# Convolution states kept by channel, seven tables in one transfer, and the last down half in two pieces

## The chip, the cores and the metric

The kernel runs on the 8 cores of one Trainium2 chip, each core with its own eighth of the batch and no exchange between them. The metric is the device time of the slowest core in microseconds (us). The kernel before takes 834.2 us, the median of 3 runs (834.2 to 834.44).

## The reference, cut to what matters

One decoder layer and a final norm. For each core there are 2048 prompt rows (one sequence) and 128 decode rows (16 sequences of 8), each 1024 wide:

```
proj = rmsnorm(x) @ w_in                      # 1024 -> 3584: q, k, v, g, bg, cg, xt of 512 each
o_ret = silu(g) * groupnorm(retention(rotary(q), rotary(k), v, state_ret))
u = cg * xt                                   # short convolution, 3 taps over the rows
ext = concat([conv_state, u])                 # conv_state: the last 2 rows of u, 512 channels
o_conv = bg * sum(conv_w[j] * ext[j:j+L]);  conv_new = ext[L:]
x = x + concat([o_ret, o_conv]) @ w_out
x = x + (silu(h2 @ w_gate) * (h2 @ w_up)) @ w_down        # h2 = rmsnorm(x), 1024 -> 2816 -> 1024
y = rmsnorm(x)                                # returned with the new conv and retention states
```

## The kernel before, in words

The 17 row tiles of 128 rows (tiles 0 to 15 prompt, tile 16 decode) go through two halves. In the mixing half (to about 335 us in the trace) they are taken in five groups, four of four prompt tiles and one of the decode tile. In the feed-forward half the groups are [0-3], [4-7], [8-10], [11-13], [14, 15, 16], gone through twice: passes 0 to 4 use 8 of the 22 blocks of hidden columns, passes 5 to 9 the other 14. The last tile of all is the decode tile, called CLOSING in the code, the third tile of pass 9.

The order of the work is one list, WORK, written out by hand as text (FIRST, MIDDLE, LAST, DRAIN, FIRST_PASS and what `_work` adds). Every engine walks this list in the same order and does its own part of each stage, waiting on semaphores. SyncE (SP) has three readings of it: `at_once`, `soon` (4 entries later) and `later` (10 entries later). Letters that matter: K loads weights by GpSimd's queue, Z takes in the convolution state, Q and C are projections, R and S are retention, V gives out the convolution state, B the output projection, F gate and up, D the down projection, E the final norm's statistics, U the final scaling and the store.

What the change touches:

- **Z**, L525 to L531 and L895. The decode state arrives by row, 32 rows x 512 channels, in a tile that shares memory with `xs`. TensorE turns it with 4 float32 matmuls against the identity (each is recorded as two), into one of the four rotating PSUM banks, and VectorE copies it into `us`, where channels are partitions.
- **V**, L574 to L581 and L973. The new state (`convT`, channels in partitions) is turned back by 4 such matmuls for the decode rows (g = 4, placed in LAST) and 4 for the prompt (g = 3, in DRAIN), copied by VectorE, and stored by SP, which waits for the copy.
- **Tables**, L1222 to L1230. When the second tile is normalised SP issues eight small loads in a row: decay and epsilon tables, the convolution state, two masks, the group norm gain, taps, and a batch selector. Users wait on `decay_in` or `const_in`.
- **State transfers**, L1203 and L1293. `load_state` and its store move 8 batches of one head, 512 KB, as 128 x 8 pieces of 512 B, eight times each way.
- **The end.** Pass 9's D stages have six down halves (3 tiles x 2 halves of 512 columns, 14 matmuls each, L672 to L685). VectorE adds each to `xr` (L1041), ScalarE squares and sums it (L821 to L830), GpSimd adds the sums and raises to -0.5 (L1155 to L1166), VectorE scales by `rstd` and `gfb` in two halves (L1047 to L1054), SP stores each half (L1324 and L1326). Tile 15's scaling (U9, second) stands after the last D in the list.

The banks: every PSUM group takes the next of four in the order of the list (`BANK`), and TensorE waits until the group four before it has been read. The q and k of tiles 4 to 15 are turned by a DMA that SP issues at stage R.x0 (L1248 to L1254), and used by TensorE at stage R.x1 (L596).

```
text += "D%d*2 " % g + "D{0} E{0} D{0} U{0} ".format(g) * (n - 1) + "E%d " % g
...
if n >= 4:
    pe.wait_ge(bank_free[n % 4], n // 4)
```

## Time and profile before

| what | before |
|---|---|
| median of 3 runs | 834.2 us |
| the profiled execution's own time | 835.1 us |
| its span (first to last instruction), slowest core | 833.5 us |
| spans of the 8 cores | 830.3 to 833.5 us |
| TensorE busy, share of the span | 800.2 us, 96% |
| VectorE, ScalarE, GpSimd busy | 372.5, 204.3, 180.5 us |
| mean granted TensorE clock | 0.997 to 0.999 |
| DMA: packets, bytes | 118090, 115.94 MB |

The profiled execution took 1.6 us more than its span, and 0.9 us more than the median of the runs shown. A busy time counts instructions of an engine, and matmuls overlap, so a busy TensorE is not one at its peak.

### The profile page before, as it was taken

The page shows a single profiled execution, that of the slowest core. Times are in us where ns is not written, and L with a number is a line of the kernel's source. Part 1 is how long each engine was busy: PE and PEld are TensorE (multiplying, and loading weights), DVE is VectorE, ACT ScalarE, POOL GpSimd, SP SyncE. Part 2 cuts the span into 40 slices and gives each one's busy share as a digit, 9 for nine tenths or more (in the row PEclk, how much of TensorE's full clock was granted, in tenths as well). Part 3 has the DMA queues.
Part 4 walks back from the last instruction along what each step waited for, and adds up shares of the span by engine and source line. Part 5 has one row for each costly group of instructions (what it writes and reads, how often), then busy time and mean ns, then how long its engine had stood idle before and what let it go on. Part 6 is the DMA issues. An engine that isn't in the chain of part 4 may idle for free.

```text
span 833.5 us, 13704 instructions; the slowest of 8 cores (830.3 to 833.5 us)
## 1 busy us (share of the span) xinstructions
PE 800.2 (96%) x4444; PEld 402.4 (48%) x4444; DVE 372.5 (45%) x704; ACT 204.3 (25%) x440; POOL 180.5 (22%) x291
## 2 busy tenths in 40 slices
PE   6899999899999999999999999999999999999996
PEld 2345545444444544444555554444444465564652
DVE  1635877976884687432322322222411422322323
ACT  4166234234232323121011011111211211211211
POOL 4643254545433443100110100000000100000001
PEclk9999999999999999999999999999999999999998
DMA  8999948668758879998898994650400130400301
GB/s 189 173 182 234 179 102 209 217 145 170 223 127 140 169 201 221 190 198 163 186 175 221 163 179 153 114 177 26 166 12 2 75 101 1 151 2 26 127 1 77
DMA packets 118090, 115.94 MB, mean 139 GB/s; under 512 B 45123, under 2 KB 99907, under 8 KB 118022
## 3 DMA queue, kind: packets, MB, share of 16 engines
q1 hardware_dynamic: 75158, 74.95, 34.1%
q0 software_dynamic: 37968, 26.74, 24.6%
q10 hardware_dynamic: 4896, 13.37, 4.2%
q8 instruction: 39, 0.64, 0.3%
q14 instruction: 29, 0.24, 0.1%
HBM read 95.84 MB, written 35.72 MB: 158 GB/s over the span
## 4 chain that ended last, share of the span: by engine, by line
PE 84%; DVE 4%; DMA 4%; issue 3%; POOL 2%; ACT 1%; DVEq 0%; ACTq 0%; POOLq 0%
PE pb L492 60%; PE pb L683 19%; DMA w_in<-w_in 4%; DVE Ccp L876 1%; PE pT L509 1%; POOL grstd L1105 1%; DVE hb L1033 1%; DVE u L951 1%; PE pS L534 1%; DVE Ccp L873 0%; PE pb L500 0%; PE pb L637 0%; DVE oT L867 0%; ACT junk L696 0%; PE pS L596 0%
## 5 line engine op out<-in xcount | busy, mean ns | idle before, releaser
L492 PE MATMUL pb<-h2T,gu 128*128 128x384 bf16 (+1 forms) x1760 | 326.2, 347 | 0.0
L492 PEld LDWEIGHTS pb<-h2T,gu 128*128 128x128 bf16 x1760 | 172.2, 98 | 151.8
L1039 DVE TENSOR_TENSOR aT<-pb,sgg 128x384 bf16<-128x384 f32 (+1 forms) x110 | 67.2, 611 | 229.6 <-PE pb L492 228.9
L819 ACT ACTIVATE sgg<-pb 128x384 bf16<-128x384 f32 (+1 forms) x110 | 58.6, 532 | 314.5 <-PE pb L492 311.9
L492 PE MATMUL pb<-h1T,w_in 128*128 128x512 bf16 x512 | 117.8, 379 | 3.9 <-ACT v_tok L748 1.9
L683 PE MATMUL pb<-wdnB,aT 128*128 128x512 bf16 x476 | 103.6, 379 | 0.0
L1091 POOL TENSOR_SCALAR ms<-ss 128x1 f32<-128x1 f32 x50 | 12.4, 248 | 389.9 <-ACT junk L696 389.4
L1046 DVE TENSOR_TENSOR xr<-pb,xr 128x512 f32<-128x512 f32 x68 | 47.0, 692 | 107.6 <-PE pb L683 107.6
L492 PE MATMUL pb<-w_in,h1T 128*128 128x512 bf16 x336 | 78.2, 379 | 3.8 <-ACT h1T L738 1.6
L492 PEld LDWEIGHTS pb<-h1T,w_in 128*128 128x128 bf16 x512 | 48.5, 98 | 59.6 <-issue 6.2
L683 PEld LDWEIGHTS pb<-wdnB,aT 128*128 128x128 bf16 x476 | 46.6, 98 | 55.8
L696 ACT ACTIVATE junk<-xr 128x1024 bf16<-128x1024 f32 x35 | 37.0, 1057 | 137.9 <-DVE xr L1046 92.8
L683 PE MATMUL pb<-wdnA,aT 128*128 128x512 bf16 x272 | 59.5, 379 | 0.0
L492 PE MATMUL pb<-w_out,oT 128*128 128x512 bf16 x256 | 59.0, 379 | 0.0
L492 PEld LDWEIGHTS pb<-w_in,h1T 128*128 128x128 bf16 x336 | 32.2, 98 | 42.4 <-issue 5.8
L683 PEld LDWEIGHTS pb<-wdnA,aT 128*128 128x128 bf16 x272 | 26.6, 98 | 31.8
L1135 POOL TENSOR_TENSOR qk_tok<-ra,rm 128x256 bf16<-128x256 f32 x34 | 30.3, 892 | 48.2 <-DVE rm L915 47.6
L492 PEld LDWEIGHTS pb<-w_out,oT 128*128 128x128 bf16 x256 | 24.5, 98 | 28.6 <-issue 0.7
L719 ACT ACTIVATE on<-pO,gnmr,grstd 128x128 bf16<-128x128 f32 x68 | 25.6, 460 | 41.0 <-POOL gnmr L1107 22.1
L1025 DVE TENSOR_TENSOR xr<-pb,xr 128x512 f32<-128x512 f32 x34 | 23.3, 689 | 21.8 <-PE pb L492 21.1
L913 DVE TENSOR_TENSOR ra<-pb,cs_sb 128x512 f32<-128x512 f32 x34 | 23.4, 687 | 19.2 <-PE pb L492 13.4
L1093 POOL TENSOR_TENSOR rstd<-ms,mhalf 128x1 f32<-128x1 f32 x50 | 29.2, 584 | 7.4
(122 smaller groups left out, 591.8 us busy)
## 6 DMA issues: line engine op xcount, KB each, us to landing
xr<-x_s SPq DMA_DIRECT2D x34, 512.0 KB, 6.9
xr<-x SPq DMA_DIRECT2D x19, 512.0 KB, 5.2
x_s<-xr ACTq DMA_DIRECT2D x17, 512.0 KB, 4.4
x_s<-xr SPq DMA_DIRECT2D x17, 512.0 KB, 3.6
y<-xr SPq DMA_DIRECT2D x16, 512.0 KB, 2.9
xin<-x SPq DMA_DIRECT2D x14, 512.0 KB, 5.5
gu<-w_gate POOLq DMA_DIRECT2D x11, 512.0 KB, 8.8
gu<-w_up POOLq DMA_DIRECT2D x11, 512.0 KB, 13.5
```

Source lines behind the costliest of these rows:

```text
L492: ins = pe.matmul(bk[:, 0:N], lhsT=lhsT, rhs=rhs, start=(i == 0), stop=(i == len(chunks) - 1))
L683: ins = pe.matmul(bk[:, :], lhsT=aT[:, a_slot(g, fc), s * 128:(s + 1) * 128], rhs=wd[:, fc - f0, half * 512:(half + 1) * 512], start=(fc = ...
L696: act.activation(out=junk[:, :], in_=src, func=AF.Square, scale=1.0 / 32.0, accum_out=ss[:, c:c + 1]).then_inc(sq_done[kind], 1)
L719: ins = act.activation(out=on[:, h * 128:(h + 1) * 128], in_=pO[:, h, :], func=AF.Identity, scale=grstd[:, h:h + 1], bias=gnmr[:, h:h + 1])
L819: act.activation(out=sgg[n % 2][:, 0:N], in_=bk[:, 0:N], func=AF.Silu).then_inc(free_sem(("f", g, fc, 0)), 1)
L913: dve.tensor_tensor(out=ra[i % 2][:, :].rearrange("p (h t d) -> p h t d", h=4, t=2), in0=ps4, in1=cos, op=ALU.mult)
L1025: dve.tensor_tensor(out=part, in0=bk[:, :], in1=part, op=ALU.add).then_inc(free_sem(("o", t, half)), 1)
L1039: dve.tensor_tensor(out=aT[:, a_slot(g, fc), 0:N], in0=bk[:, 0:N], in1=sgg[FO[g, fc] % 2][:, 0:N], op=ALU.mult).then_inc(free_sem(("f", g, ...
L1046: dve.tensor_tensor(out=part, in0=bk[:, :], in1=part, op=ALU.add).then_inc(free_sem(("d", g, s, half)), 1)
L1091: mark(pool.tensor_scalar(out=ms[:, c:c + 1], in0=ss[:, c:c + 1], scalar1=EPS, scalar2=None, op0=ALU.add))
L1093: pool.tensor_tensor(out=rstd[:, c:c + 1], in0=ms[:, c:c + 1], in1=mhalf[:, 0:1], op=ALU.pow).then_inc(rs_done[kind], 1)
L1135: pool.tensor_tensor(out=dst[:, :, 0, :], in0=ra4[:, :, 0, :], in1=rm4[:, :, 0, :], op=ALU.subtract)
```

## The change

The host hands over and takes back the convolution states as [128 channels, 4, rows], so Z becomes one VectorE copy from the loaded tile and V a store straight from `convT` or the new `convP`; three groups leave the bank order. The seven tables become one tensor of 424 columns (1696 B a partition), loaded by one DMA with one semaphore. The retention states are laid out so that a partition's 4 KB are contiguous in HBM in both directions, and `retp` likewise (2 KB). At the end the last down half is two pieces of 256 columns; VectorE multiplies each by `gfb` into `xr3` as soon as it is added; ScalarE squares three parts, scales the second half of `xr3` by `rstd` and stores it by its own queue, while VectorE scales the first half and SP stores it. Tile 15's scaling moves ahead of the last half.

```diff
-        text += "D%d*2 " % g + "D{0} E{0} D{0} U{0} ".format(g) * (n - 1) + "E%d " % g
-    text += "U9"
+        if g < 9:
+            text += "D%d*2 " % g + "D{0} E{0} D{0} U{0} ".format(g) * (n - 1) + "E%d " % g
+    text += "D9*3 E9 D9 U9 D9 E9 U9 D9*2 E9 U9"
...
+def dcols(g, s, part):
+    if g == 9 and s == 2:
+        return (slice(0, 512), slice(512, 768), slice(768, 1024))[part]
+    return slice(part * 512, (part + 1) * 512)
...
 tensor:
-                elif stage == "Z":
-                    pe.wait_ge(sc_in, 16)
-                    bk, done = bank_for("z")
-                    for cc in range(4):
-                        ins = pe.matmul(bk[:, cc * 32:(cc + 1) * 32], lhsT=sc_tok[0:32, cc, :], rhs=identf[0:32, 0:32], ...)
...
-                elif stage == "V":
-                    pe.wait_ge(convT_done, 1 if g == 4 else 2)
-                    for cc in range(4):
-                        ins = pe.matmul(bk[0:nr, cc * 128:(cc + 1) * 128], lhsT=convT[:, cc, 0:nr], rhs=identf[:, :], ...)
...
 scalar, stage E of CLOSING: three parts instead of two; new stage:
+                elif stage == "U" and T[k] == CLOSING:
+                    act.wait_ge(last_done, 2)
+                    act.wait_ge(rs_done[2], NT)
+                    act.activation(out=xr[3][:, 512:1024], in_=xr[3][:, 512:1024], func=AF.Copy,
+                                   scale=rstd[:, c:c + 1]).then_inc(last_done, 1)
+                    act.wait_ge(last_done, 3)
+                    act.dma_start(out=y_d[CLOSING * 128:(CLOSING + 1) * 128, 512:1024], in_=xr[3][:, 512:1024]).then_inc(y_out[3], 16)
...
 vector, Z:
-                    bk = filled(dve, "z")
-                    dve.tensor_copy(out=us[:, :, 0:2], in_=bk[:, 0:128]...)
+                    dve.wait_ge(sc_in, 16)
+                    dve.wait_ge(tab_in, 16)
+                    mark(dve.tensor_copy(out=us[:, :, 0:2], in_=convT[:, :, :]...))
 vector, V (both copies of 512 columns) removed; the prompt's state goes to convP
 vector, D of the last half:
+                    if g == 9 and s == 2 and half:
+                        drained(dve, ("d", g, s, half))
+                        dve.tensor_tensor(out=xr[3][:, c], in0=part, in1=gfb[:, c], op=ALU.mult).then_inc(last_done, 1)
...
 gpsimd, closing: a third wait and addition before the power
+                    pool.wait_ge(sq_done[2], NT + 2)
+                    mark(pool.tensor_tensor(out=ms[:, c:c + 1], in0=ms[:, c:c + 1], in1=ss[:, 3 * NT + 1:3 * NT + 2], op=ALU.add))
...
 sync:
-                        for dst, src in ((sig[:, :, :], sig_d), (geps[:, :, :], geps_d)):
-                            sp.dma_start(out=dst, in_=src).then_inc(decay_in, 16)
-                        sp.dma_start(out=sc_tok[0:32, :, :], in_=sc_d.rearrange("b (c n) -> b c n", c=4)).then_inc(sc_in, 16)
-                        for dst, src in ((maskp[:, :], maskp_d), (masks[:, :], masks_d), (gngT[:, :], gngT_d),
-                                         (cwT[:, :, :], cwT_d), (m1c[:, :], m1_d)):
-                            sp.dma_start(out=dst, in_=src).then_inc(const_in, 16)
+                        sp.dma_start(out=tab[:, :], in_=tab_d).then_inc(tab_in, 16)
+                        sp.dma_start(out=convT[:, :, :], in_=sc_d).then_inc(sc_in, 16)
...
-                sp.dma_start(out=Rf[it % 2][:, :, :], in_=sr_d[b0:b0 + HB, h, :, :].rearrange("b d v -> d b v"))
+                sp.dma_start(out=Rf[it % 2][:, :, :], in_=sr_d[h, it % 2])
...
                 elif stage == "V":
-                    drained(sp, ("v", g))
+                    sp.wait_ge(convT_done, 1 if g == 4 else 2)
```

## Rows read from the trace of the kernel before

**Rows 1.** Windows, 334 to 544 us: busy PE, PEld, DVE, ACT, POOL, clock, DMA share, GB/s

```profile
334.00:544.00 210.00, 210.00 (x1069) 104.47 (x1068) 61.94 (x92) 29.14 (x54) 18.57 (x25) 1.00 0.89 175
```

**Rows 2.** Table of cores, core 3 (core 1 is the profiled one)

```profile
core 3: 833.2 us, clock 0.998
```

**Rows 3.** Timeline of TensorE around stage Z: start, us, instructions

```profile
48.90 1.07 PE L529 MATMUL pb<-identf,xs 32*128 32x32 f32 x8
49.90 1.90 PE L492 MATMUL pb<-w_in,h1s 128*128 128x512 bf16 x8
```

**Rows 4.** Line 579, both V stages: duration min/median/max ns, first and last start

```profile
L579 PE MATMUL pb<-identf,convT x16: 271/272/297, 277.2 to 333.2; 128*32 128x128 f32 x8, 128*2 128x128 f32 x8
```

**Rows 5.** Timeline of TensorE, the wait for the weights of BC

```profile
56.75 1.89 PE L492 MATMUL pb<-h1T,w_in 128*128 128x512 bf16 x8 [1.49 <-DMA w_in<-w_in]
```

**Rows 6.** DMA queues from 26 to 40 us: packets, MB, share of 16 engines

```profile
q1 hardware_dynamic: 836, 0.22, 12.6%
```

**Rows 7.** SP's timeline, two issues of the qkT transpose on core 1

```profile
195.22 1.22 SPq L1253 DMA_TRANSPOSE qkT<-qk_tok  x1
...
275.35 1.22 SPq L1253 DMA_TRANSPOSE qkT<-qk_tok  x1
```

**Rows 8.** TensorE's use of those two transposes on core 1, in its timeline

```profile
201.19 0.39 PE L596 MATMUL pS<-qkT 128*128 128x128 bf16 x4
...
283.34 0.39 PE L596 MATMUL pS<-qkT 128*128 128x128 bf16 x4
```

**Rows 9.** Core 3: issue of the second of them, and its use

```profile
273.75 1.73 SPq L1253 DMA_TRANSPOSE qkT<-qk_tok  x1
...
283.33 0.38 PE L596 MATMUL pS<-qkT 128*128 128x128 bf16 x4 [1.44 <-DMA qkT<-qk_tok]
```

**Rows 10.** DMA issues: us to landing of that transpose, core 1, then core 3

```profile
qkT<-qk_tok SPq DMA_TRANSPOSE x1, 6.5
...
qkT<-qk_tok SPq DMA_TRANSPOSE x1, 9.3
```

**Rows 11.** Timeline of the end, from 825 us

```profile
825.62 0.69 DVE L1046 TENSOR_TENSOR xr<-pb,xr 128x512 f32<-128x512 f32 x1 [2.33 <-PE pb L683]
826.23 1.28 DVE L1053 SCALAR_TENSOR_TENSOR xr<-xr,rstd,gfb_sb 128x1024 f32<-128x1024 f32 x1
826.41 0.63 ACT L829 ACTIVATE junk<-xr 128x512 bf16<-128x512 f32 x1 [2.19 <-DVE xr L1046]
...
827.28 0.28 POOL L1163 TENSOR_TENSOR ms<-ms,ss 128x1 f32<-128x1 f32 x1 [2.68 <-ACT junk L829]
...
827.70 0.57 POOL L1165 TENSOR_TENSOR rstd<-ms,mhalf 128x1 f32<-128x1 f32 x1
828.37 1.42 DVE L1053 SCALAR_TENSOR_TENSOR xr<-xr,rstd,gfb_sb 128x512 f32<-128x512 f32 x2 [0.86 <-POOL rstd L1165]
829.19 0.33 SPq L1324 DMA_DIRECT2D y<-xr  x1
829.86 0.33 SPq L1326 DMA_DIRECT2D y<-xr  x1
```

**Rows 12.** DMA issues, us to landing: the first and the second half of the last tile

```profile
y<-xr SPq DMA_DIRECT2D x1, 256.0 KB, 2.5
...
y<-xr SPq DMA_DIRECT2D x1, 256.0 KB, 2.9
```

**Rows 13.** Groups by form: a 128-column addition on DVE, a 1024-column square on ACT

```profile
L1006 DVE TENSOR_TENSOR xs<-pb,xs 128x128 f32<-128x128 f32 x4 | 1.2, 292 | 0.5 <-DVE bnag L858 0.5
...
L696 ACT ACTIVATE junk<-xr 128x1024 bf16<-128x1024 f32 x35 | 37.0, 1057 | 137.9 <-DVE xr L1046 92.8 <-DVE xr L1025 45.1
```

**Rows 14.** Timeline of TensorE: 32 matmuls of 128 columns, each with its weight load

```profile
100.88 1.95 PE L500 MATMUL pb<-h1s,w_in 128*128 128x128 bf16 x32
```

**Rows 15.** Timeline: GpSimd's addition of epsilon under a VectorE instruction

```profile
14.47 1.28 DVE L893 SCALAR_TENSOR_TENSOR hb<-xin,rstd,g1b_sb 128x1024 bf16<-128x1024 f32 x1 [4.59 <-POOL rstd L1093]
14.60 1.24 POOL L1091 TENSOR_SCALAR ms<-ss 128x1 f32<-128x1 f32 x1 [0.30 <-ACT junk L696]
```

More of the change, by code:

```diff
@@ L315, in build_program @@
             cs = sb(mix, "cs_sb", [NT, 2, 64])
[L316 to L317 removed]
+            tab = sb(mix, "tab_sb", [sum(TABLE.values())])
             ra = [sb(mix, "ra%d" % i, [512]) for i in range(2)]
@@ L524, in tensor_program @@
                     turn(("x", T[k]), 8, lambda a: hb0[:, a * 128:(a + 1) * 128])
-                elif stage == "Z":
-                    pe.wait_ge(sc_in, 16)
-                    bk, done = bank_for("z")
-                    for cc in range(4):
-                        ins = pe.matmul(bk[:, cc * 32:(cc + 1) * 32], lhsT=sc_tok[0:32, cc, :], rhs=identf[0:32, 0:32],
-                                        start=True, stop=True)
-                    ins.then_inc(done, 1)
                 elif stage == "s":
@@ L676, in tensor_program @@
                     wd = wdnA if g < 5 else wdnB
+                    part = dcols(g, s, half)
                     if g in (0, 5):
@@ L682, in tensor_program @@
                             drained(pe, ("f", g, max(fc, f1 - 3), 1))
-                        ins = pe.matmul(bk[:, :], lhsT=aT[:, a_slot(g, fc), s * 128:(s + 1) * 128],
-                                        rhs=wd[:, fc - f0, half * 512:(half + 1) * 512], start=(fc == f0), stop=(fc == f1 - 1))
+                        ins = pe.matmul(bk[:, 0:part.stop - part.start], lhsT=aT[:, a_slot(g, fc), s * 128:(s + 1) * 128],
+                                        rhs=wd[:, fc - f0, part], start=(fc == f0), stop=(fc == f1 - 1))
                     ins.then_inc(done, 1)
@@ L824, in scalar_program @@
                         act.wait_ge(*prior.pop())
-                        for half in range(2):
+                        for half in range(3):
                             drained(act, ("d", g, k, half))
-                            part = slice(half * 512, (half + 1) * 512)
-                            c = 2 * NT + t if half == 0 else 3 * NT
+                            part = dcols(g, k, half)
+                            c = 2 * NT + t if half == 0 else 3 * NT + half - 1
                             act.activation(out=junk[:, part], in_=xr[k][:, part], func=AF.Square, scale=1.0 / 32.0,
@@ L1044, in vector_program @@
                     dve.wait_ge(xb_in[s], 16 * IO[g, s])
-                    part = xr[s][:, half * 512:(half + 1) * 512]
-                    dve.tensor_tensor(out=part, in0=bk[:, :], in1=part, op=ALU.add).then_inc(free_sem(("d", g, s, half)), 1)
+                    c = dcols(g, s, half)
+                    part = xr[s][:, c]
+                    dve.tensor_tensor(out=part, in0=bk[:, 0:c.stop - c.start], in1=part, op=ALU.add
+                                      ).then_inc(free_sem(("d", g, s, half)), 1)
+                    if g == 9 and s == 2 and half:
+                        drained(dve, ("d", g, s, half))
+                        dve.tensor_tensor(out=xr[3][:, c], in0=part, in1=gfb[:, c], op=ALU.mult).then_inc(last_done, 1)
                 elif stage == "U":
@@ L1051, in vector_program @@
                     c = 2 * NT + t
-                    for part in (slice(0, 512), slice(512, 1024)) if t == CLOSING else (slice(0, 1024),):
-                        dve.scalar_tensor_tensor(out=xr[k][:, part], in0=xr[k][:, part], scalar=rstd[:, c:c + 1],
-                                                 in1=gfb[:, part], op0=ALU.mult, op1=ALU.mult).then_inc(y_done, 1)
+                    part = slice(0, 1024)
+                    if t == CLOSING:
+                        part = slice(0, 512)
+                    dve.scalar_tensor_tensor(out=xr[k][:, part], in0=xr[k][:, part], scalar=rstd[:, c:c + 1],
+                                             in1=gfb[:, part], op0=ALU.mult, op1=ALU.mult).then_inc(y_done, 1)
         def gpsimd_program(pool):
@@ L1348, in sync_program @@
             for s in range(4):
-                sp.wait_ge(y_out[s], 16 * (sum(s < len(T) for T in FFN) + int(s == FFN[-1].index(CLOSING))))
+                sp.wait_ge(y_out[s], 16 * (sum(s < len(T) for T in FFN) + int(s == 3)))
             for q in (cvp_out, cvs_out, rp_out):
@@ L1399 @@
     y_sample = np.concatenate([R[c]["y"][SEQ:].reshape(DEC_PER, DEC_SEQ, D) for c in range(NCORES)], 0)
[L1400 to L1402 removed]
+    convp = np.stack([R[c]["convp"].transpose(2, 1, 0).reshape(2, CW) for c in range(NCORES)], 0)[None]
+    retp = np.stack([R[c]["retp"].transpose(1, 0, 2) for c in range(NCORES)], 0)[None]
+    convs = np.concatenate([R[c]["convs"].transpose(2, 1, 0).reshape(DEC_PER, 2, CW) for c in range(NCORES)], 0)[None]
     back = np.argsort(HALVES)
[L1404 removed]
+    rets = np.concatenate([R[c]["rets"].transpose(1, 3, 0, 2, 4).reshape(DEC_PER, H, HD, HD)[back]
+                           for c in range(NCORES)], 0)[None]
     return (y_prompt.astype(np.float32), y_sample.astype(np.float32), convp.astype(np.float32),
```

118 lines of the change are left out of this document (44 added, 74 removed).

## The prediction

> **What bounds the kernel now.** I read the windows first. Between 334 and 544 us TensorE is busy for all of 210.00 us, while no other engine passes a third [rows 1]; the feed-forward half goes on so until its last matmul. So whatever moves TensorE's arrival at the feed-forward half moves the end by as much, as long as no transfer is then late. Second, the table of cores: the spans run from 830.3 to 833.5 us and the slowest decides; core 1 is at 833.5 us and core 3 at 833.2 us [rows 2]. TensorE's waits tell them apart from the rest. Core 1 loses 1.49 us at the weights of block BC [rows 5], core 3 loses 1.44 us at a q and k transpose made by DMA [rows 9]. Third, the timeline of the end: after the last matmul there is a chain of one instruction on each engine in turn, and then a store [rows 11]. The change touches TensorE's work, the DMA stream of the start, and this chain, so these three are costed.
>
> The profiled execution took 835.1 us against a median of 834.2 us, 0.9 us more. I work out differences on its trace and take them from the median.
>
> **TensorE's turns.** Z is 8 recorded matmuls that start at 48.90 us, and the next work starts at 49.90 us, so Z holds the engine for 1.00 us [rows 3]. The 16 of V have the same duration, 272 ns [rows 4], 8 in each of two stages, so they hold it for 1.0 us each. Together 3.0 us go. What follows each stage on TensorE was waiting for nothing, so the time moves forward unless a transfer stops it further on. There are two such places.
>
> First, Z is ahead of the BC weights. On core 1 TensorE reaches them 1.49 us early already [rows 5]; without Z it would be 2.5 us early, and there Z's microsecond is worth nothing by itself. It is worth what the transfer gains (next part). On cores that don't wait there it is worth up to 1.0 us.
>
> Second, the V of the decode rows lies at 277 us, between SP's issue of a q and k transpose at 275.35 us and its use at 283.34 us [rows 7, 8]. That is 8.0 us, of which 1.0 is V. The transpose landed after 6.5 us on core 1 and 9.3 us on core 3 [rows 10]. On core 3 the use came 9.58 us after the issue, 1.44 of them waiting [rows 9], so up to 8.1 us cost nothing. Without V this falls to 7.1 us. Core 1 stays inside it; core 3 waits 2.4 us instead of 1.4 and gains nothing from the removal. What makes the transpose late is the load of the first feed-forward weights by GpSimd's queue at the same time, which the change leaves. So for the slowest core I take V at 277 us as worth 0 to 1.0 us. The V at 332 us has only TensorE-bound work after it, and is worth 1.0.
>
> Removing three keys from the rotating banks leaves every distance of four as it was, except for the four groups after each, which wait for one group fewer. VectorE loses two copies of 512 columns, near 277 and 333 us, where TensorE doesn't wait for it: nothing.
>
> **The tables and states.** SP issued its eight small loads in the seven microseconds before 26 us. In the 14 us after that its queue moved 836 packets of 0.22 MB in 12.6% of 16 engines, beside the weight stream [rows 6]. 12.6% of 14 x 16 us is 28.2 us of engine time, 34 ns a packet. Eight loads of up to 128 rows become two, some 770 packets fewer, 48 for each engine, so 48 x 34 ns = 1.6 us that the weight stream could have back before BC. The low end is 0 (short packets fit between the weight queue's), the high end 2.9 us, at twice the time for a packet, 60 ns, and it can't be more than core 1 can use, 2.5 us. I take 1.6 us for core 1, because that price is from the same stretch, and 1.0 us, Z's own, for cores that wait for nothing there. The Trainium skill, DMA: Bandwidth & Descriptors, section Bandwidth, puts the floor of a 4 KB load at 64 packets of about 10.5 ns; an estimate by that page would be 48 x 10.5 ns = 0.5 us, and core 1 would then gain 0.5 us at BC in place of 1.6. Rows 6 speak for the larger one.
>
> ScalarE, VectorE and GpSimd wait for the one table instead of two semaphores; it is issued where the first of the small loads was, and one load lands no later than the last of seven, so nothing. The state transfers go from 512 B to 4 KB pieces. TensorE never waits for them on any core, so what they save is worth nothing on the path. SP's waits on V's copies go, and its queue is never the last to arrive. The prompt's convolution state leaves in 128 pieces of 32 B; only a later weight load of GpSimd's and SP's last wait need it, and both come tens of microseconds after it.
>
> **The end.** The half that is split costs TensorE the same: 32 matmuls of 128 columns with their weight loads took 1.95 us, 61 ns each [rows 14], below the 108 ns of a 256-column one (an addition of 0.69 us after 2.33 us of waiting makes 3.02 us for 14 matmuls of 512 columns [rows 11], halved), so a load hides under each. The last piece's addition: 692 ns for 512 columns and 292 ns for 128 [rows 11, 13] make 0.43 us for 256, so 0.26 less. Its square: 1057 ns for 1024 columns and 630 ns for 512 [rows 11, 13] make 0.42, so 0.21 less. GpSimd's sum and power stay as they are after it, since the second of three additions is done while TensorE works on the last piece. So `rstd` comes at 827.80 instead of 828.27 us.
>
> Before, VectorE scaled the halves one after the other and SP issued at 829.19 and 829.86 us [rows 11]. After, VectorE's half is issued at 828.7 and ScalarE's, at the 0.63 us of its square [rows 11], at 828.6 us. The last issue is 1.15 us earlier. But both transfers now start together. They landed 2.5 and 2.9 us after their issues [rows 12], that is 1.07 us apart, and this is 0.4 us more than the issues stood apart: they ran one behind the other. Two at once therefore end about 0.5 to 0.7 us after a single one would. From 828.7 + 2.5 + 0.65 = 831.9 us, and with some of the 2.9 as fixed completion 832.1 us, against 832.76 us. I take 0.7 us; the ends are 0.3 (nothing but the shorter add and square, less a slip) and 1.3 us (no collision).
>
> Tile 15's scaling, 1.28 us, was off the path behind the last addition [rows 11]; now it must fit between two. Counting back from 825.62 in steps of 3.02 and 1.51 us, it starts near 823.2 us and ends near 824.5, just after the first piece is ready at 824.1. Addition, VectorE's own semaphore and the multiplication by `gfb` fill until 825.5 us, 0.1 us before the last piece. A slip of 0.1 to 0.2 us is inside the low end.
>
> A VectorE instruction with two SBUF inputs stopped GpSimd once: adding epsilon took 1.24 us under a 1.28 us scaling [rows 15], against 0.28 us for an addition as small [rows 11]. The new multiplication of the last piece is such an instruction and ends near 826.7 us, 0.1 us ahead of GpSimd's addition at 826.8. The Trainium skill, SBUF — State Buffer, section Who interferes with whom, says that of two such instructions the later one fully blocks for the whole of the other, the issue order deciding. Should VectorE run late, `rstd` would be late by the rest of one multiplication, at most 0.4 us, and the end would gain 0.3 instead of 0.7 us.
>
> **Sum.** For a core that no transfer stops: 1.0 + 1.0 + 1.0 + 0.7 = 3.7 us. Core 1: 1.6 + 1.0 + 1.0 + 0.7 = 4.3 us, to a span of 829.2. Core 3: 1.0 + 0 + 1.0 + 0.7 = 2.7 us, to 830.5. The slowest is then core 3: 833.5 to 830.5, 3.0 us less. Another execution has other cores late, but with eight of them one usually is; I take 3.2 us off the median of 834.2: **831.0 us**.
>
> **Rivals.**
> 1. Nothing is swallowed, and fewer packets shorten the start on all cores. 3.7 us, up to 5.2 with 1.6 for 0: 829.0 to 830.3 us. For it: only 1 of 8 cores waited for that transpose. Against: six other cores never wait at BC in full, so they can't gain from the stream. Chance 0.19.
> 2. The stream isn't shorter and Z's microsecond is lost at BC too, and the end gives 0.3: 1.0 + 0.3 to 1.0 + 1.0 + 0.3, so 831.7 to 832.5 us. For it: two more cores wait at BC, for less than a microsecond. Against: rows 6. Chance 0.17.
> 3. It doesn't do what it says: the turns lie in front of waits on every slowest core, so that only the end moves, and a late `rstd` takes most of that. 0.3 less to 1.0 more: 833.9 us, within 832.6 to 835.8. For it: two places shown above. Against: the V at 332 us has no transfer behind it. Chance 0.08.
> 4. Slower: 4 KB pieces hold each DMA engine longer, and the transposes of q and k, short pieces on the same queue, come late. Place: the nine between 104 and 260 us. The tightest is issued at 195.22 and used at 201.19 us [rows 7, 8], 6.0 us, and one beside a weight load took 6.5 us [rows 10]. Price: 1.44 us each, as on core 3 [rows 9], on five of them is 7.2 us, less 3.2: 838.2 us. It decides once landings pass 6 us. Against: the bytes are the same and the packets fewer. Chance 0.05.
>
> The forecast keeps 0.51, from 830.3 to 831.6 us. Within 0.2% of 834.2 us, about what a measurement of this kernel can tell from no change, means 832.5 to 835.9 us. Faster: 0.51 + 0.19 + 0.17 = 0.87; same 0.08; slower 0.05. The range takes in the forecast and the first two rivals with their bounds: 829.0 to 832.5 us.
>
> **What would show it.** No matmul of lines 529 and 579 in the trace after; BC's weights land 1.6 us earlier on core 1, or the wait there is longer; the first F work after the last mixing reached 3 us earlier on a free core and about 2 on one that waits at the qkT transpose after 275 us; both last stores issued within 0.2 us of each other, 3.1 us after the start of the last addition instead of 4.24 us, and landing within some 0.6 us of each other. The forecast is wrong if VectorE or GpSimd, not a transfer, ends a new wait of TensorE, or if the last addition to the end stays at 7.9 us.

## The result, and the profile after

The changed kernel took 831.59 us (median of 6 runs, 830.53 to 832.57), the kernel before 834.73 us (6 runs, 834.2 to 835.78). The ratio is 0.9959, with a 95% interval of 0.9947 to 0.9971: 3.1 us less, where 3.2 us were forecast. Measured again among the experiments the ratio was 0.9966 (0.9953 to 0.9979). Executions in which the cores of one die ran throughout at a lower granted clock, and which took over 1.5% longer, are in none of the ratios and means below.

The profiled execution took 832.57 us, the longest of the six, with a span of 831.0 us, against 835.1 us and 833.5 us before. The table of cores of the changed kernel, to be set beside [rows 2]:

```profile
core 0: 831.0 us, clock 0.995
core 1: 827.4 us, clock 0.998
core 2: 829.3 us, clock 0.997
core 3: 827.5 us, clock 0.998
core 4: 827.5 us, clock 0.998
core 5: 830.2 us, clock 0.996
core 6: 829.2 us, clock 0.998
core 7: 827.7 us, clock 0.998
```

The two slowest cores, 0 and 5, are those with the lowest mean granted clock. This was not in the prediction, and the timeline of TensorE on core 0, at the place of [rows 5], shows what it is:

```profile
50.97 1.89 PE L492 MATMUL pb<-w_in,h1T 128*128 128x512 bf16 x8
55.11 3.22 PE L492 MATMUL pb<-h1T,w_in 128*128 128x512 bf16 x8 [2.25 <-DMA w_in<-w_in]
58.13 0.63 PE L581 MATMUL pS<-qkT 128*128 128x128 bf16 x4
```

The same place on core 6 of the same execution:

```profile
50.98 1.89 PE L492 MATMUL pb<-w_in,h1T 128*128 128x512 bf16 x8
54.25 1.89 PE L492 MATMUL pb<-h1T,w_in 128*128 128x512 bf16 x8 [1.38 <-DMA w_in<-w_in]
55.97 0.39 PE L581 MATMUL pS<-qkT 128*128 128x128 bf16 x4
```

Both reach the weights of block BC (the part of `w_in` that gives `cg`) before they have landed. Core 6 waits 1.38 us and goes on at the pace it had. Core 0 waits 2.25 us, and then its eight matmuls take 3.22 us instead of 1.89. From the start of these matmuls to the turn of q and k behind them (line 509) it is 6.02 us on core 0 and 4.34 on core 6, 1.68 us more for the same work. The windows of core 0 (busy PE, clock, DMA share, GB/s) put this on the clock:

```profile
50.90:52.80 1.90, 1.90 (x10) 1.00 1.18 163
55.10:58.20 3.10, 3.09 (x9) 0.56 1.14 159
58.20:61.20 3.00, 3.00 (x27) 0.88 1.21 176
61.80:70.00 8.20, 8.01 (x52) 1.00 1.09 207
```

The granted clock is 1.00 (2.4 GHz) before the wait, 0.56 behind it, which is mostly its lower level of 1.2 GHz, and 1.00 again from 61.8 us. So here a wait of 2.25 us cost 3.9 us. Core 5 has the same after a wait of 2.27 us for `h1T`, at 27.32 us, which no part of the change touches. In the kernel before, core 5 waited 2.25 us at that same place and went on at a clock of 1.00. The fall does not follow every such wait.

This explains the profiled execution and not the median. In the other five executions the slowest core ends between 829.0 and 830.8 us with a mean clock of 0.997 to 0.999; what held it there is not shown, as they have no trace.

The waits at BC before were 0.81, 1.49 and 0.45 us on cores 0, 1 and 2, 0.34 us on the mean of eight. After the change they are 2.25, 0.31, 1.54, 0.51, 1.38 and 1.37 us on cores 0, 1, 2, 4, 6 and 7, 0.92 us on the mean. BC's weights landed at 54.5 us before and 53.8 us after (means of eight cores): 0.7 us earlier, not 1.6. (On core 1, which the prediction names, it is 56.5 to 53.2 us, but the cores of one execution differ by as much.) The matmuls of [rows 3, 4] are gone.

At the second place of the prediction, the use of the transpose issued near 275 us, the profiled execution has waits on cores 0 and 5 alone, 0.22 and 0.89 us, with landings 7.0 and 7.7 us after the issue. Core 5, TensorE's timeline, beside [rows 9]:

```profile
281.86 0.38 PE L581 MATMUL pS<-qkT 128*128 128x128 bf16 x4 [0.89 <-DMA qkT<-qk_tok]
```

The other traced execution of the changed kernel (`e8_after_again`, below) has no wait above 0.21 us there.

The end, from its timeline on core 0, beside [rows 11]:

```profile
824.05 0.42 DVE L1033 TENSOR_TENSOR xr<-pb,xr 128x256 f32<-128x256 f32 x1 [0.31 <-PE pb L669]
824.57 0.42 ACT L815 ACTIVATE junk<-xr 128x256 bf16<-128x256 f32 x1 [0.76 <-DVE xr L1033]
824.58 0.42 DVE L1037 TENSOR_TENSOR xr<-xr,gfb_sb 128x256 f32<-128x256 f32 x1
824.90 0.19 ACT L815 ACTIVATION_READ_ACCUMULATOR junk<-xr 128x1 f32 x1
825.51 0.19 POOL L1159 TENSOR_TENSOR ms<-ms,ss 128x1 f32<-128x1 f32 x1 [1.36 <-ACT junk L815]
825.85 0.57 POOL L1161 TENSOR_TENSOR rstd<-ms,mhalf 128x1 f32<-128x1 f32 x1
826.51 0.72 ACT L824 ACTIVATE xr<-xr,rstd 128x512 f32<-128x512 f32 x1 [1.43 <-POOL rstd L1161]
826.52 0.75 DVE L1046 SCALAR_TENSOR_TENSOR xr<-xr,rstd,gfb_sb 128x512 f32<-128x512 f32 x1 [1.51 <-POOL rstd L1161]
827.31 0.37 ACTq L827 DMA_DIRECT2D y<-xr  x1
827.34 0.33 SPq L1314 DMA_DIRECT2D y<-xr  x1
```

The same two stores in the DMA issues, with the time from issue to landing, beside [rows 12]:

```profile
y<-xr ACTq DMA_DIRECT2D x1, 256.0 KB, 3.0
y<-xr SPq DMA_DIRECT2D x1, 256.0 KB, 2.8
```

The two stores are issued 0.03 us apart, the later one 3.29 us after the last addition began (4.23 before), and land within 0.2 us of each other. The pieces are as costed: addition, square and multiplication take 0.42 us each. From the last addition to the power it is 1.80 us, where 1.61 was worked out and 2.08 stood before.

### The profile page after: what moved, and what is told of

It reads as the page before. It is cut to its first block, busy times and chain, and to the rows that moved or that the text cites. A ratio compares the mean times of both kernels' runs of the same rounds, so it can differ in the third digit from the quotient of the medians.

```text
span 831.0 us, 13628 instructions; the slowest of 8 cores (827.4 to 831.0 us)
## 1 busy us (share of the span) xinstructions
PE 794.8 (96%) x4380; PEld 401.8 (48%) x4434; DVE 370.9 (45%) x704; ACT 205.6 (25%) x443; POOL 180.6 (22%) x292
## 4 chain that ended last, share of the span: by engine, by line
PE 84%; DMA 4%; DVE 4%; issue 3%; POOL 2%; ACT 1%; ACTq 0%; DVEq 0%; POOLq 0%; SPq 0%
PE pb L492 61%; PE pb L669 19%; DMA w_in<-w_in 4%; DVE Ccp L870 1%; PE pT L509 1%; POOL grstd L1098 1%; DVE hb L1019 1%; DVE u L945 1%; PE pS L527 1%; DVE Ccp L867 0%; PE pb L500 0%; PE pb L622 0%; DMA xin<-x 0%; ACT junk L682 0%; DVE oT L861 0%
## 5 line engine op out<-in xcount | busy, mean ns | idle before, releaser
L669 PE MATMUL pb<-wdnB,aT 128*128 128x512 bf16 (+1 forms) x478 | 102.1, 373 | 0.6
L1033 DVE TENSOR_TENSOR xr<-pb,xr 128x512 f32<-128x512 f32 (+1 forms) x69 | 47.2, 684 | 105.5 <-PE pb L669 105.5
L1011 DVE TENSOR_TENSOR xr<-pb,xr 128x512 f32<-128x512 f32 x34 | 23.3, 689 | 22.7 <-PE pb L492 21.2
```

The lines of the kernel that those rows point to most:

```text
L669: ins = pe.matmul(bk[:, 0:part.stop - part.start], lhsT=aT[:, a_slot(g, fc), s * 128:(s + 1) * 128], rhs=wd[:, fc - f0, part], start=(fc = ...
L1011: dve.tensor_tensor(out=part, in0=bk[:, :], in1=part, op=ALU.add).then_inc(free_sem(("o", t, half)), 1)
L1033: dve.tensor_tensor(out=part, in0=bk[:, 0:c.stop - c.start], in1=part, op=ALU.add).then_inc(free_sem(("d", g, s, half)), 1)
```

## Experiments

All were timed beside the kernel before. Since one late core decides a run's time, I also give the **mean span**: the mean over the eight cores and all compared runs, as its difference to the same number of the kernel before in the same session, a set of runs timed together (831.9 us in the first two sessions, 833.2 us in the last two), with a 95% interval. It tells parts of half a microsecond apart, and the time of the slowest core doesn't. For the changed kernel it was -3.14 us (+-0.19) in the second session. (The 3.48 us that one expectation below names sets the six executions of the result against the kernel before of another session.)

### The four parts alone

Each is the kernel before with one part of the change's diff and nothing else. `e1_turns`, the convolution states by channel:

```diff
-                elif stage == "Z":
-                    pe.wait_ge(sc_in, 16)
...
-                elif stage == "V":
...
+                    mark(dve.tensor_copy(out=us[:, :, 0:2], in_=convT[:, :, :].rearrange("p c (b j) -> p (c b) j", j=2)))
...
+                        sp.dma_start(out=convT[:, :, :], in_=sc_d).then_inc(sc_in, 16)
```

> The kernel before with the convolution states by channel alone (Z and both V off TensorE). Theory 'swallowed': the two V stages count 1.0 us each on a free core, Z's 1.0 us is lost at the wait for the BC weights on most cores, so the slowest core gains 1.0 to 2.0 us. Theory 'full': three turns of 1.0 us each, 3.0 us less, about 831.7 where before has 834.7.

Measured: ratio 0.9991 (0.9980 to 1.0002), mean span -1.35 us (+-0.27). The slowest core gained 0.5 us, less than either theory gave. `e2_table`, the seven tables as one:

```diff
-                        for dst, src in ((sig[:, :, :], sig_d), (geps[:, :, :], geps_d)):
...
+                        sp.dma_start(out=tab[:, :], in_=tab_d).then_inc(tab_in, 16)
```

> The kernel before with the seven tables as one transfer alone. Theory 'packets' (34 ns each, 48 per engine): the BC weights land 1.6 us earlier, cores that wait there gain up to 1.5 us, the slowest 0.5 to 1.5 us. Rival 'hidden': short packets fit between the weight queue's, BC lands within 0.5 us of before, 0 to 0.3 us.

Measured: 0.9989 (0.9978 to 1.0000), -0.57 us (+-0.19). In its trace BC's weights landed at 54.1 us (mean of eight cores), 0.3 us earlier than before and not 1.6, so the rival was right about the landing; but the gain is above its 0.3 us. `e3_tail`, the end:

```diff
+    text += "D9*3 E9 D9 U9 D9 E9 U9 D9*2 E9 U9"
...
+                elif stage == "U" and T[k] == CLOSING:
```

> The kernel before with the new end alone (256-column pieces, scaling on two engines, two queues). Both theories: from the start of the last addition to the end of the span 6.9 to 7.0 us instead of 7.9, so 0.9 to 1.0 us less. If the gain of the changed kernel comes from the turns and tables only, this one is within 0.3 us of before.

Measured: 0.9992 (0.9983 to 1.0002), -0.44 us (+-0.18). From the last addition to the end it is 6.97 us (mean of eight cores), as expected; but the 7.9 us set against it were core 1's alone. The mean before was 7.53, so there were 0.6 us to gain and not 0.9. `e4_states`, the retention states in 4 KB pieces:

```diff
-                sp.dma_start(out=Rf[it % 2][:, :, :], in_=sr_d[b0:b0 + HB, h, :, :].rearrange("b d v -> d b v")
+                sp.dma_start(out=Rf[it % 2][:, :, :], in_=sr_d[h, it % 2]).then_inc(rf_in[it % 2], 16)
```

> The kernel before with the retention states in 4 KB pieces alone. Theory: TensorE never waits for them, so within 0.3 us of before. Rival: they free the DMA engines between 87 and 254 us so that a q and k transpose late on some cores lands earlier, 0.5 to 1.5 us less on the slowest core.

Measured: 0.9996 (0.9987 to 1.0006), 0.00 us (+-0.21). The states are worth nothing either way, which also ends the rival in which they make the transposes late.

The three others add up to 2.4 us, not 3.1. The turns fall short by most: 3.0 us of TensorE's work gone, 1.35 us gained. The waits for BC account for most of the difference. In `e1_turns` they are 1.78 to 3.53 us on seven cores, 2.05 us on the mean of eight against 0.34 before: 3.0 - 1.7 = 1.3 us. That the sum meets the 1.35 us so well is in part luck: the waits are of one execution, three of whose cores also lost some 1.7 us each to the clock, and its own mean span (831.0 us) is only 0.7 us below the traced one before (831.7). Core 1 of `e1_turns`, TensorE's timeline:

```profile
51.44 1.89 PE L486 MATMUL pb<-w_in,h1T 128*128 128x512 bf16 x8
56.86 2.82 PE L486 MATMUL pb<-h1T,w_in 128*128 128x512 bf16 x8 [3.53 <-DMA w_in<-w_in]
```

and its windows (as above):

```profile
50.00:56.80 6.80, 3.33 (x16) 1.00 1.17 158
56.80:64.00 7.20, 7.14 (x44) 0.76 1.16 158
```

Here too the clock is down behind the wait, and a mean clock of 0.996 or less is found on 31% of the cores' runs, against 8% in the kernel before. That is the likely reason why the slowest core gained only 0.5 us of the 1.35; no run tests it. Of V's two microseconds little was lost: in this trace no core waits 0.8 us or more for the transpose that is used at 283 us. V was not put back by itself.

### Two parts together, and Z put back

`e5_turns_table` has the turns and the tables; `e6_z_kept` is the changed kernel with Z's four matmuls kept on TensorE, in their PSUM bank and with a small VectorE copy out of it, though nothing of it is used:

```diff
+                elif stage == "Z":
+                    bk, done = bank_for("z")
+                    for cc in range(4):
+                        ins = pe.matmul(bk[:, cc * 32:(cc + 1) * 32], lhsT=identf[0:32, :], rhs=identf[0:32, 0:32],
+                                        start=True, stop=True)
+                    ins.then_inc(done, 1)
```

> The kernel before with two parts of the change together: the convolution states by channel (no stage Z, no V) and the tables as one transfer; the end and the retention states stay as before. Alone the turns took 1.35 us off the mean span of the cores and the table 0.57 us. If the two are worth what each is alone, the mean falls by 1.9 us (to 830.0). If Z's microsecond only counts once the BC weights land earlier (each covers for the other), it falls by 2.6 to 3.0 us (to 829.0 to 829.3), which with the 0.44 us of the end is the whole 3.48 us of the change; and the share of core runs at a clock of 0.996 or less, 31% in the turns alone, goes down to 15% or less. The rival, that the retention states are needed as well, would leave it at 1.9 us.

> The changed kernel with Z's eight passes kept on TensorE (four small products with a bank taken and given back, 8 passes, as long as before) though nothing reads them. If Z's microsecond is swallowed by the wait for the BC weights, as the three cores that wait 1.4 to 2.3 us there say, the mean of the cores stays within 0.3 us of the changed kernel (828.4 to 828.7) and the clock falls after that wait get rarer. If it counts in full, the mean goes up by 0.9 to 1.0 us (829.4). Between them, if five of eight cores wait there by 0.3 to 2.3 us, about half: 0.4 to 0.6 us.

> The changed kernel, nothing altered, so that the other three and it are measured on one chip beside the kernel before. Both theories: 0.9959 of the kernel before, within 0.9945 to 0.9972; the mean of the cores 828.4, within 0.3 us.

Measured: `e8_after_again`, the changed kernel unaltered, -3.14 us and 0.9966 (mean span 828.8 us, 0.4 above the 828.4 expected). `e5_turns_table` -2.60 us (+-0.23), ratio 0.9972 (0.9962 to 0.9982): 0.7 us more than the two alone, and with the end's 0.44 us this is the whole without the states.

The landing of BC's weights shows how each covers for the other (means of eight cores, one execution each): 54.5 us before, 54.1 with the table alone, 55.3 with the turns alone, 53.9 with both. The waits for them were 0.34, 0.35, 2.05 and 0.95 us. So the turns need the table twice: they bring TensorE to BC earlier, and alone they also let BC land later. Three traces with the start of the kernel before agree within 0.1 us on the landing, five with the changed start in the first two sessions within 0.2 us. Clocks of 0.996 or less went from 31% to 12% of the cores' runs.

`e6_z_kept` -2.63 us (+-0.25), ratio 0.9989 (0.9979 to 0.9998): Z is worth 0.5 us of its 1.0 on the mean. Its waits for BC are 0.24 and 1.04 us on two cores, 0.16 us on the mean, against 0.99 us in `e8_after_again`; that is 0.83 us less waiting for 1.0 us more work. That leaves 0.17 us of the 0.5; the rest lies further on, where this execution has a wait of 0.57 us on the mean that `e8_after_again` has not. By the metric itself, the slowest core, Z costs more than its own length: 833.8 us against 831.7, and the intervals of the two ratios only touch, at 0.9979. Core 3 of `e6_z_kept`, TensorE's timeline:

```profile
283.98 0.58 PE L589 MATMUL pS<-qkT 128*128 128x128 bf16 x4 [2.16 <-DMA qkT<-qk_tok]
```

and its windows from there:

```profile
270.00:281.70 11.70, 11.36 (x68) 1.00 1.06 123
283.90:288.50 4.60, 4.52 (x17) 0.63 0.77 238
```

Cores 3 and 4 waited 2.16 and 2.21 us for the transpose of [rows 9], and both had the clock down behind it (windows of 8 us: 0.79). They are the slowest of that run, at 833.8 and 832.3 us, where the others end between 827.7 and 830.2. This contradicts my expectation that the falls would get rarer with Z kept: they were on 17% of the cores' runs against 4%. Whether the late transposes come from Z or are of this execution is not settled by one trace, and neither is what made the slowest core lose 2.0 us.

### What a packet costs

`e9_packets` loads the same table in 8 slices with one DMA:

```diff
-    tab_d = din("tab", [128, sum(TABLE.values())])
+    tab_d = din("tab", [8, 128, sum(TABLE.values()) // 8])
...
-                        sp.dma_start(out=tab[:, :], in_=tab_d)
+                        sp.dma_start(out=tab[:, :].rearrange("p (a w) -> p a w", a=8), in_=tab_d.rearrange("a p w -> p a w"))
```

> The changed kernel with the one table laid out in 8 slices, so that its one transfer is 1024 pieces of 212 B instead of 128 of 1.7 KB: 896 more packets, 56 for each DMA engine, of the same bytes and issued at the same place. This prices a packet in the stretch ahead of the BC weights. At the prediction's 34 ns they land 56 x 34 = 1.9 us later (55.7 against a mean of 53.8 us over the cores of the changed kernel) and the mean span rises by 1.6 to 1.9 us. If a packet costs 5 to 10 ns there, as the 929 packets fewer of the change and its 0.6 us suggest, they land 0.3 to 0.6 us later and the mean span rises by 0.2 to 0.5 us.

Measured: 0.9984 (0.9969 to 0.9999), -1.93 us (+-0.39). That is 1.2 us worse than `e11_no_gfb` below (-3.15 us, same session), which is the changed kernel up to the end; the changed kernel itself was not run in the last two sessions. BC's weights landed at 55.5 us against its 54.4 us, means of eight cores: 1.1 us for 56 packets on each engine, 19 ns each. The 53.8 us of the expectation can't be the base: in the last two sessions three traces with the changed start have 54.4 to 54.5 us. So the price is between the two numbers of the expectation (whose 929 packets are those of `e2_table`; the change took 796 away). Not all of the 1.2 us is the packets' own: four cores also wait 1.31 to 2.60 us at 284 to 286 us for the late transpose, as in `e6_z_kept`. The DMA queues from 26 to 40 us on core 1 show why 34 ns was too much; after the change and in `e9_packets`, beside 836 packets and 12.6% in [rows 6]:

```profile
q1 hardware_dynamic: 259, 0.23, 6.3%
```

```profile
q1 hardware_dynamic: 1048, 0.26, 14.9%
```

The change took 577 packets away in this stretch and 6.3 points of 224 us, 14.1 us: 24 ns for each small packet that went. The 34 ns were the mean over all packets of the queue, and those that stay are larger (54 ns each). Nor is a packet's time all lost to the other queue: before, the two queues' shares were 99.5% and 12.6%, over 100% together.

The price is not one number either. For each packet on an engine it is 19 ns here, 14 ns from the kernel before to the changed one, 28 ns from `e1_turns` to `e5_turns_table` (807 packets fewer on core 1, 1.4 us), and 5 ns from the kernel before to `e2_table` (929 fewer, 0.3 us).

### The order of the work

If the waits cost what they show, work that needs no new weights should go in front of them. `e7_g_first` moves a G block ahead of the first C block:

```diff
-         "Q0 R0.10 Z4 Q4 G0 X1 Q0 R0.03 K0 C0 R0.11 G0 X1 Y1 R0.12 Y1 R0.20 C0 G0 P1 R0.21 G0 R0.13 X1 R0.04 C0 P1 G4 "
+         "Q0 R0.10 Z4 Q4 G0 X1 Q0 R0.03 K0 G0 C0 R0.11 X1 Y1 R0.12 Y1 R0.20 C0 G0 P1 R0.21 G0 R0.13 X1 R0.04 C0 P1 G4 "
```

> The changed kernel with one block of a G stage (eight 512 column matmuls, 1.73 us, whose weights have long been there) moved ahead of the first block of C, which is the one that waits for the BC weights. Nothing is added. If those waits (2.25, 1.54, 1.38, 1.37, 0.51 and 0.31 us on six cores of the profiled run, 0.92 us on the mean) cost what they show, the first use of the weights comes 1.73 us later, the waits fall to 0.5 us on one core and none elsewhere, and the mean of the cores falls by 0.7 to 0.9 us (to 827.6); where the fall of the clock behind the wait goes as well, the slowest core falls by 1 to 1.5 us, to 829. The rival: the wait is only put off, to the X weights or to a transfer behind them in the same queue; then nothing changes, within 0.2 us.

Measured: 0.9967 (0.9954 to 0.9980), -2.88 us (+-0.25): nothing gained, 0.26 us lost against `e8_after_again`. The waits for BC are gone on all cores, and each core has this one instead:

```profile
57.98 0.22 PE L591 MATMUL pO<-v_tok,ST 128*128 128x128 bf16 x1 [1.26 <-DVE ST L972]
```

The moved block had stood between the scores and their use, and covered VectorE's work on them. 1.26 us for 0.99 us is 0.27 us worse, which is what was measured within its interval. `e10_g_first_c_moved` keeps that cover and moves a C block up instead:

```diff
-         "Q0 R0.10 Z4 Q4 G0 X1 Q0 R0.03 K0 C0 R0.11 G0 X1 Y1 R0.12 Y1 R0.20 C0 G0 P1 R0.21 G0 R0.13 X1 R0.04 C0 P1 G4 "
-         "R0.22 C0*3 X1 R0.30 Y1 R0.31 R0.14 C0 R0.23 C0*3 R0.32 C0 R0.24 P1 R0.33 Y1 C0 P1 ")
+         "Q0 R0.10 Z4 Q4 G0 X1 Q0 R0.03 K0 G0 C0 R0.11 G0 X1 Y1 R0.12 Y1 R0.20 C0 C0 P1 R0.21 G0 R0.13 X1 R0.04 C0 P1 G4 "
+         "R0.22 C0*2 X1 R0.30 Y1 R0.31 R0.14 C0 R0.23 C0*3 R0.32 C0 R0.24 P1 R0.33 Y1 C0 P1 ")
```

> As the earlier run with a G block ahead of the first block of C, but the G block is not taken from behind the first scores: those keep their cover, and a block of C moves up one place to where the later G block was. In the earlier run every core waited 1.26 us there for VectorE's scores, in place of the 0.99 us on the mean that they had waited for the BC weights. If that is all that went wrong, the mean span falls by 0.9 to 1.0 us below the changed kernel (828.8 to 827.9) and the slowest by 1 us. The rival: the moved block of C comes before its weights or its groups' buffers are ready, and the wait turns up there (63 to 67 us): within 0.3 us of the changed kernel.

Measured: 0.9955 (0.9937 to 0.9973), -4.47 us (+-0.29) on the mean span, 1.3 us more than `e11_no_gfb`, the stand-in for the changed kernel in that session; but the time of the slowest core is the same (0.9957 for `e11_no_gfb`). The mean gained more than the 0.9 to 1.0 us expected, and for another reason: TensorE's waits between 50 and 110 us add up to 4.25 us on the mean against 6.01 in `e11_no_gfb`, 1.8 us less. Of this 0.6 us is at BC and 2.0 us is in two waits at 90 and 104 us at which the move was not aimed; a longer wait at 78 us takes 1.1 us of it back. Both expectations also missed the place of the new wait, at 78 us. Core 6, TensorE's timeline:

```profile
74.55 0.61 PE L509 MATMUL pT<-identb,qk_tok 128*128 128x128 bf16 x8
78.13 0.38 PE L581 MATMUL pS<-qkT 128*128 128x128 bf16 x4 [2.97 <-ACT qkT L758]
```

and ScalarE's on the same core:

```profile
75.83 1.06 ACT L682 ACTIVATE junk<-xin 128x1024 bf16<-128x1024 f32 x1 [3.60 <-DMA xin<-x]
76.79 0.19 ACT L682 ACTIVATION_READ_ACCUMULATOR junk<-xin 128x1 f32 x1
76.88 1.00 ACT L758 ACTIVATE qkT<-pT 128x1024 bf16<-128x1024 bf16 x1
```

The copy of q and k that TensorE needs stands behind a square on ScalarE, and that square waits for a load of `x`. All cores wait 1.85 to 2.97 us there, 2.49 on the mean, against 1.37 us in the changed kernel, and on seven of eight the clock is down behind it. The last version sends the copy first:

```diff
-         "R0.22 C0*2 X1 R0.30 Y1 R0.31 R0.14 C0 R0.23 C0*3 R0.32 C0 R0.24 P1 R0.33 Y1 C0 P1 ")
+         "R0.22 C0 R0.30 X1 Y1 C0 R0.31 R0.14 C0 R0.23 C0*3 R0.32 C0 R0.24 P1 R0.33 Y1 C0 P1 ")
```

> The version of the run before last (a G block ahead of the first C block, one C block moved up) with one more move in the written order: the turn of q and k of tile 3 (R0.30) goes ahead of the square of the next tile (X1), and one block of C from before it goes behind it. There ScalarE's copy of the turned q and k stood behind that square, which waited 3.60 us for the load of x (issued at 65.5, there at 75.8 us), so that TensorE waited 2.97 us at 78 us on core 6 and 2.49 us on the mean of the cores, with its clock down behind it on seven of eight. If that order is the cause, the wait at 76 to 78 us is under 0.5 us on every core, the clock stays up there, and the mean span falls by 1 to 2 us more, to 0.9925 to 0.9935 of the kernel before. The rival: the waits behind it, for oT at 91 us and v_tok at 105 us, grow by what is saved (they had shrunk from 1.36 and 1.88 us to 0 and 0.8 us), so the mean gains under 0.5 us. Of the slowest core both say less, since a late transpose at 283 us (2.93 and 2.20 us waited on two cores) swallows what comes before it: ratio 0.993 to 0.9955.

Measured: 0.9944 (0.9929 to 0.9959), -4.96 us (+-0.38). The wait at 78 us is gone, as is the 1.37 us that even the kernel before had there, and the clock stays up there. But core 6 now shows:

```profile
74.01 0.39 PE L581 MATMUL pS<-qkT 128*128 128x128 bf16 x4
...
85.30 1.89 PE L492 MATMUL pb<-h1T,w_in 128*128 128x512 bf16 x8 [1.16 <-DVE u L945]
88.55 3.61 PE L492 MATMUL pb<-w_in,h1T 128*128 128x512 bf16 x16 [1.36 <-DVE oT L963]
```

VectorE ends two waits behind it, on every core: 1.16 us that is new, and 1.36 us that had gone. The wait for `v_tok` near 103 us is back too, 1.93 us on the mean against 1.15. So the rival was right about what comes back. The mean gained 0.5 us and not 1 to 2, from another session and with intervals of 0.3 and 0.4 us, so the 0.5 itself is not certain. On the mean this version beats both kernels, by 1.8 us over `e11_no_gfb` (-4.96 against -3.15, sessions with like kernels before: 833.1 and 833.2 us). By the slowest core the intervals of 0.9944 and 0.9957 overlap.

### GpSimd's late addition

In the timeline of the end GpSimd's third addition starts at 825.51 us, 0.42 us after ScalarE's sum is read (824.90 + 0.19). Elsewhere this takes 0.14 to 0.16 us. `e11_no_gfb` takes away the VectorE instruction beside it, and so leaves `gfb` out of the last 256 columns of the last tile:

```diff
-                        dve.tensor_tensor(out=xr[3][:, c], in0=part, in1=gfb[:, c], op=ALU.mult).then_inc(last_done, 1)
+                        if half == 1:
+                            dve.tensor_tensor(out=xr[3][:, c], in0=part, in1=gfb[:, c], op=ALU.mult).then_inc(last_done, 1)
+                        else:
+                            dve.tensor_copy(out=xr[3][:, 768:772], in_=part[:, 0:4]).then_inc(last_done, 1)
```

> The changed kernel without one VectorE instruction of the end: the multiplication by gfb of the last 256 columns is replaced by a copy of 4 columns, so gfb is left out of those columns of the last tile. In the changed kernel GpSimd's third addition starts 0.42 us after ScalarE's sum has been read, against 0.14 to 0.16 us for the same handover elsewhere, and just when that multiplication (0.42 us) ends. If GpSimd is held up by it (shared port), the addition comes 0.25 to 0.28 us earlier: from the last addition to the power 1.52 to 1.55 us instead of 1.80, and the mean span falls by 0.2 to 0.3 us. If not, the power stays at 1.80 us, and only VectorE's own scaling could move.

Measured: 0.9957 (0.9937 to 0.9977), -3.15 us (+-0.39), and the addition is as late. Core 1:

```profile
823.70 0.42 ACT L815 ACTIVATE junk<-xr 128x256 bf16<-128x256 f32 x1 [0.76 <-DVE xr L1033]
823.71 0.17 DVE L1040 COPY xr<-xr 128x4 f32<-128x4 f32 x1
824.02 0.18 ACT L815 ACTIVATION_READ_ACCUMULATOR junk<-xr 128x1 f32 x1
824.65 0.19 POOL L1162 TENSOR_TENSOR ms<-ms,ss 128x1 f32<-128x1 f32 x1 [1.37 <-ACT junk L815]
```

With VectorE idle from 823.88 us the addition still starts 0.45 us after the read, and from the last addition to the power it is 1.80 or 1.81 us on all eight cores. So it isn't this VectorE instruction. What holds it stays open.

## Why the prediction came out right, and where its steps did not

The time, 831.59 us, is in the range and 0.6 us above the forecast, and the difference to the kernel before, 3.1 us, is close to the 3.2 of the forecast. That it is so close is in part luck. On the mean of the eight traced cores the last addition begins 2.4 us earlier (824.2 to 821.8 us), where 3.0 us was forecast for a core that nothing stops, and the end gives 0.6 us. In the traced execution the slowest core lost its time in another place than the forecast had it lose.

**Z, V and the wait at BC: right in kind.** That Z's microsecond is worth at BC only what the transfer gains was the prediction's first place, and `e1_turns`, `e5_turns_table` and `e6_z_kept` bear it out on the mean of the cores: 1.35 us without the table, 2.60 with it where the sum of both is 1.92, and 0.5 us lost when Z is put back. What failed is the sentence that other cores gain up to 1.0 us since they wait for nothing there. Without Z most of them are too early as well: five of eight cores wait there by 0.5 us or more after the change, two did before.

**The stream before BC: too large.** The term "48 x 34 ns = 1.6 us" came to 0.7 us in the changed kernel, and to 0.3 us with the table alone. The number of packets was right: 796 fewer between 22 and 60 us on core 1, 50 for each engine. The price was the mean of a queue whose other packets are larger. What a packet added in `e9_packets` was 19 ns, and 0.7 us over 50 is 14 ns. The high end of this term takes 60 ns for twice 34, which would be 68; nothing hangs on it, as the term was capped at 2.5 us. The estimate by the Trainium skill (DMA: Bandwidth & Descriptors, section Bandwidth), 10.5 ns a packet and 0.5 us, was nearer to the 0.7 us than the row that I preferred; the prices measured, 5 to 28 ns, lie on both sides of it.

**The transpose at 283 us: right mechanism, wrong weight.** The time from issue to use that costs nothing fell from 8.1 to 7.05 us on cores that wait there, where 7.1 was worked out, and from 7.99 to 6.9 us on those that don't. The price of a late landing was right too: with 9.3 us from issue to landing, core 4 of `e9_packets` waited 2.53 us, where the prediction had 2.4. But in both traced executions of the changed kernel the waits there were short; the latest landing was 7.7 us after its issue. The forecast's slowest core was one stopped there, at 1.0 us less gain than the others. In the profiled execution it was instead one whose clock had fallen.

**The clock: missed.** No step of the prediction priced a wait at more than its own length. Of the eight spans after, the six without a fall end at 829.3 us at the latest. Core 0, at 831.0 us, lost 1.68 us to the clock behind its wait at BC, and this decided the profiled execution. It is no rule for the changed kernel: a mean clock of 0.996 or less is found on 4% of its cores' runs. In the kernel before, no stretch of 8 us between 24 and 815 us is under 0.99 on any core.

**The end: right sum, with two terms off.** Forecast 0.7 us; the traces show 7.53 us from the last addition to the end before and 6.92 after (means of eight cores), 0.6 us, and `e3_tail` measured 0.44 us. The last issue is 0.94 us earlier, not 1.15, of which GpSimd's late addition takes 0.2. Two stores at once end 3.6 us after their issue and one behind the other 3.3 us, 0.3 us more. The slip of the additions was 0.04 us. The port on which the prediction spent a rule of the Trainium skill (SBUF — State Buffer, section Who interferes with whom) played no part: VectorE's multiplication ends at 825.00 us, before ScalarE's sum is there, and taking it away changed nothing. [rows 15] agree with the rule; no run here puts it to the test at the end.

**The states: right**, 0.00 us.

## What to carry to other kernels

Work that is taken off the bound engine ahead of a load buys only the time until that load lands; look on every core at how early the engine would come there, not only at the cores that wait already. Price what is removed from a queue by the difference between two traces or a run with more of it, not by the queue's mean, and expect a spread: here it was 5 to 28 ns for like packets. And a wait is to be priced with what may stand behind it: here about one in four of those of 2 us or more had the clock down behind it and cost 1.4 to 1.7 us again. So it can pay to put filling work in front of a late transfer, after looking what that work covered where it stood. Here that was measured on the mean of the cores, and not on the slowest.

## What was not expected of the hardware

- Behind some TensorE waits the granted clock fell to its lower level for some 3 us. In the fourteen traces of these runs TensorE waited 2.0 us or more 83 times between 24 and 300 us. Behind 23 of these waits the mean clock of the next 5 us was 0.66 to 0.69, behind the other 60 it was 1.00 (those near 105 us are all among the 60). Of the 19 waits of 2.5 us or more 12 had a fall, and one of 3.64 us (core 5 of `e9_packets`, 57 us) had none: its next eight matmuls took 1.89 us. In `e10_g_first_c_moved` a wait of 1.85 us had a fall behind it and one of 1.89 us had none. In `e8_after_again` core 2 waited 2.17 us for BC with none, as TensorE's timeline shows:

```profile
54.27 1.89 PE L492 MATMUL pb<-h1T,w_in 128*128 128x512 bf16 x8 [2.17 <-DMA w_in<-w_in]
```

What decides was not found.

- The same transpose by DMA landed after 3.5 to 7.7 us on the cores of one execution, and after up to 9.0, 9.3 and 9.4 us in three others.
- Without the table, the convolution states by channel let BC's weights land later, 55.3 against 54.5 us (means of eight cores, one execution each), though its queue has only 31 packets more between 22 and 60 us on core 1. More of them fall early: between 26 and 40 us it moved 1054 packets in 14.8% of 16 engines, against 836 in 12.6% [rows 6]. Whether this is the reason was not tested.
